# Softmax weights of four attentions: the scaling by reciprocal sums moves from VectorE into the transposing product

## The diff under test

The weights stay as the exponentials left them. VectorE takes the reciprocals of the row sums and makes from them, for each head, two 64x64 diagonals, one above the other on the 128 partitions (the product of an upper and a lower triangle of ones is the identity). TensorE multiplies each half of 64 queries of a 128x128 tile of weights by its diagonal, which transposes and scales it in one product; the halves go to two banks, and within a bank the tiles of both heads stand in a row, 64 columns each. The copy by ScalarE puts the halves side by side again. The semaphore probs_scaled now says that the diagonals are ready.

```diff
         def attention_turned(which, u):
 
-            return BIG[:, 16 + u % 2 * 2:18 + u % 2 * 2, :] if which == "odd" else WORK[:, 20 + u % 2 * 2:22 + u % 2 * 2, :]
+            two = BIG[:, 16 + u % 2 * 2:18 + u % 2 * 2, :] if which == "odd" else WORK[:, 20 + u % 2 * 2:22 + u % 2 * 2, :]
+            return two.rearrange("p b t -> p (b t)")
+
+        def turned_halves(ap):
+
+            return ap.rearrange("p (i h c) -> p h i c", h=2, c=HD)
+
+        QUERY_HALVES = [slice(HD * i, HD * i + HD) for i in range(2)]
+        BY_DIAGONALS = ("even", "odd", "mla", "na")
+
+        def sum_diagonals(which, u):
+
+            tile = {"even": BIG[:, 29, 0:TC], "odd": BIG[:, 24, TC:T], "mla": SPARE[:, 5, 0:TC], "na": SPARE[:, 6, 0:TC]}[which]
+            return tile[:, u % 2 * P:u % 2 * P + P].rearrange("p (b c) -> p b c", b=2)
...
+                    nt = len(key_tiles(which, pairs[u][1]))
                     for b in range(2):
-                        for i in range(len(key_tiles(which, pairs[u][1]))):
-                            mm = pe.transpose(pb[4 + b][:, tok(i)], attention_probs(which, u)[:, b, tok(i)], C("ident"))
+                        for i in range(nt):
+                            o = slice((b * nt + i) * HD, (b * nt + i + 1) * HD)
+                            for h, half in enumerate(QUERY_HALVES):
+                                weights = attention_probs(which, u)[half, b, tok(i)]
+                                if which in BY_DIAGONALS:
+                                    mm = pe.matmul(pb[4 + h][:, o], weights, sum_diagonals(which, u)[half, b, :], start=True,
+                                                   stop=True)
+                                else:
+                                    mm = pe.transpose(pb[4 + h][:, o], weights, C("ident")[half, half])
                     mm.then_inc(probs_turned, 1)
...
                             mm = pe.matmul(mix_bank(which, u)[HD * b:HD * b + HD, 0:P], attention_values(which, tile, ch),
-                                           attention_turned(which, u)[:, b, tok(i)], start=i == 0, stop=i == len(keys) - 1)
+                                           attention_turned(which, u)[:, tok(b * len(keys) + i)], start=i == 0,
+                                           stop=i == len(keys) - 1)
...
                 dve.reciprocal(st[:, 1, :], st[:, 4, :])
                 dve.drain()
+                if which in BY_DIAGONALS:
+                    for b in range(2):
+                        ins = dve.scalar_tensor_tensor(out=sum_diagonals(which, u)[:, b, :], in0=C("iu"), scalar=st[:, 1, b:b + 1],
+                                                       in1=C("il"), op0=ALU.mult, op1=ALU.mult)
+                    ins.then_inc(probs_scaled, 1)
+                    return
                 for b in range(2):
                     probs = attention_probs(which, u)[:, b, 0:nk]
                     ins = dve.tensor_scalar(probs, probs, st[:, 1, b:b + 1], None, ALU.mult)
...
-                    act.activation(attention_turned(which, u)[:, :, 0:nk], banks[:, 4:6, 0:nk], ACT.Copy).then_inc(turned_copied, 1)
+                    act.activation(turned_halves(attention_turned(which, u)[:, 0:2 * nk]),
+                                   banks[:, 4:6, 0:nk].rearrange("p h (i c) -> p h i c", c=HD), ACT.Copy).then_inc(turned_copied, 1)
```

More of the change, by code:

```diff
@@ L389, in build @@
         probs_ready = sem("probs_ready")
-        probs_scaled = sem("probs_scaled")
+        probs_scaled = sem("probs_scaled_or_diagonals_ready")
         probs_turned = sem("probs_transposed")
```

## The computation

```python
def attend(q, k, v):
    s = jnp.einsum('bqhgd,bkhd->bhgqk', q, k).astype(jnp.float32)
    p = jax.nn.softmax(s, axis=-1).astype(v.dtype)
    return jnp.einsum('bhgqk,bkhd->bqhgd', p, v)
```

## The kernel as it stood

| what | value |
|---|---|
| median of 3 runs | 2491.78 us (2486.28 to 2492.4) |
| the profiled execution, its own time | 2487.92 us |
| its span in the profile | 2486.1 us |
| TensorE busy, weight loads busy | 2385.2 us, 1922.4 us |
| VectorE, ScalarE, GpSimd busy | 1712.9, 1062.8, 380.5 us |
| share of TensorE in the chain that ended last | 83% |

### One profiled run, no edit

The page is one execution under the profiler, slowest core; times in us unless marked ns, Lnnn a source line. Parts: engine busy times, 40 slices in busy tenths (PEclk is TensorE's granted clock), DMA queues, the critical chain, the costliest instruction groups (busy, mean ns, idle before and its releaser), DMA issues.

```text
span 2486.1 us, 45211 instructions
## 1 busy us (share of the span) xinstructions
PE 2385.2 (96%) x17410; PEld 1922.4 (77%) x17410; DVE 1712.9 (69%) x2826; ACT 1062.8 (43%) x1748; POOL 380.5 (15%) x350
## 2 busy tenths in 40 slices
PE   6999999998888999999999999989999999999998
PEld 4888888866776878888788888767888885678877
DVE  3877787666565787778887763687777324776666
ACT  4232224356444622322523222475556334656354
POOL 2000001022444200000100001101002711211052
PEclk9999999999999999999999999999999999999999
DMA  7655663210000365566465553315564222113311
GB/s 294 225 194 191 194 201 125 93 39 3 4 4 19 104 215 194 192 194 203 144 216 193 191 176 99 109 38 161 186 184 138 90 97 91 31 52 128 117 45 52
DMA packets 89012, 324.76 MB, mean 131 GB/s; under 512 B 9888, under 2 KB 11040, under 8 KB 88096
## 3 DMA queue, kind: packets, MB, share of 16 engines
q1 hardware_dynamic: 86768, 310.15, 38.3%
q0 software_dynamic: 2096, 12.55, 1.5%
HBM read 321.49 MB, written 1.18 MB: 130 GB/s over the span
## 4 chain that ended last, share of the span: by engine, by line
PE 83%; DVE 8%; issue 3%; ACT 3%; DMA 1%; DVEq 1%; POOLq 0%; POOL 0%; ACTq 0%; SPq 0%
PE bank L522 20%; PE bank L523 20%; PE bank L524 20%; PE bank L532 5%; PE bank L533 3%; PE bank L1519 1%; DVE row_statistics L1577 1%; PE bank L1548 1%; PE bank L1530 1%; DMA projections<-stream_k 1%; DVE weights_hi_lo L427 1%; DVE work L1602 1%; PE bank L2414 1%; PE bank L1969 1%; PE bank L531 1%
## 5 line engine op out<-in xcount | busy, mean ns | idle before, releaser
L422 ACT ACTIVATE weights_hi_lo<-weight_ring 128x1024 fp32r<-128x1024 f32 (+1 forms) x338 | 352.2, 1042 | 992.0 <-PE bank L524 933.9
L522 PE MATMUL bank<-input_hi,weights_hi_lo 128*128 128x512 f32 (+1 forms) x1688 | 643.2, 381 | 12.3 <-DVE input_lo L866 4.5
L427 DVE TENSOR_TENSOR weights_hi_lo<-weight_ring,weights_hi_lo 128x1024 fp32r<-128x1024 f32 (+1 forms) x333 | 403.4, 1211 | 351.4 <-ACT weights_hi_lo L422 349.8
L523 PE MATMUL bank<-input_lo,weights_hi_lo 128*128 128x512 f32 (+1 forms) x1688 | 639.8, 379 | 0.0
L524 PE MATMUL bank<-input_hi,weights_hi_lo 128*128 128x512 f32 (+1 forms) x1688 | 639.5, 379 | 0.0
L522 PEld LDWEIGHTS bank<-input_hi,weights_hi_lo 128*128 128x128 f32 x1688 | 318.8, 189 | 79.0 <-issue 16.0
L524 PEld LDWEIGHTS bank<-input_hi,weights_hi_lo 128*128 128x128 f32 x1688 | 318.8, 189 | 59.6
L523 PEld LDWEIGHTS bank<-input_lo,weights_hi_lo 128*128 128x128 f32 x1688 | 318.8, 189 | 59.3 <-issue 0.7
L806 POOL TENSOR_TENSOR work<-work 128x512 f32<-128x512 f32 (+1 forms) x48 | 68.4, 1426 | 1225.2 <-ACT work L691 1224.3
L598 DVE CUSTOM_DVE_ANT_0 work<-weight_ring,extra_tiles 128x1024 f32<-128x1024 f32 x176 | 224.5, 1275 | 35.8 <-issue 13.2
L522 PE MATMUL bank<-hidden_hi_lo,weights_hi_lo 128*128 128x512 f32 x632 | 246.8, 390 | 0.0
(11 more groups left out here) (598 smaller groups left out, 3725.2 us busy)
## 6 DMA issues: line engine op xcount, KB each, us to landing
weight_ring<-stream_k SPq DMA_DIRECT2D x481, 512.0 KB, 3.4
weight_ring<-stream_f SPq DMA_DIRECT2D x64, 448.0 KB, 3.4
weight_ring<-stream_f SPq DMA_DIRECT2D x32, 512.0 KB, 3.7
projections<-stream_k SPq DMA_DIRECT2D x14, 512.0 KB, 6.5
extra_tiles<-condrows POOLq DMA_DIRECT2D x3, 1024.0 KB, 8.2
constants<-consts POOLq DMA_DIRECT2D x1, 2112.5 KB, 8.3
residual_stream<-xin SPq DMA_DIRECT2D x1, 2048.0 KB, 10.4
work<-nabias POOLq DMA_DIRECT2D x1, 2048.0 KB, 9.3
```

Of the source, the lines that this page charges most:

```text
L422: act.activation(split_place(place)[:, 0, 0:words], w[:, 0:words], ACT.Copy).then_inc(hi_ready, 1)
L427: eng.tensor_tensor(split_place(place)[:, 1, 0:words], ring[:, n % RING, 0:words], split_place(place)[:, 0, 0:words].bitcast(F32), ALU.sub ...
L522: pe.matmul(out, weights[:, 0, w], x_hi, start=first, stop=False)
L523: pe.matmul(out, weights[:, 0, w], x_lo, start=False, stop=False)
```

## Expected

TensorE was taken to set the pace outside four attention stages, VectorE to be busiest in three of them and TensorE in the third. Savings of 5, 6, 3.5 and 3.5 us took 2492 to 2474 us, between 2464 and 2486.

## On the chip

New time over old: 1.0096, so slower.

| | before | after |
|---|---|---|
| median | 2491.78 us | 2515.17 us (2512.89 to 2516.02) |
| ratio to before | | 1.0096, 95% interval 1.0084 to 1.0109 |
| span in the profile | 2486.1 us | 2513.4 us |
| TensorE busy, instructions | 2385.2 us, 17410 | 2426.7 us, 18466 |
| VectorE busy | 1712.9 us | 1696.9 us |

The change made the kernel slower by 23 us, 1.0% (0.8 to 1.1). VectorE did 16 us less, TensorE 41.5 us more, in 1056 more instructions.

The account below looks back on a forecast made before the run.

Parts of the forecast that it names:

- The form that the new products have: Attention transposing step: products of 64 rows and 64 columns, priced from the chunk products at 0.034 us each beyond the first's 0.22.
- forecast 13 us less of tensor work: TensorE in the four attentions: two halves cost 0.07 instead of 0.107 us, so 352 transposes save about 13 us.
- The opposite case: Transposing step: float32 product halves run in sequence, 16 taking 1.8 us instead of 1.09, giving 2510 us; any slowdown over 0.3%: 0.05.
- VectorE would do 20 us less: VectorE in the four attentions: diagonals instead of scaled weights save 0.45, 0.4 or 0.2 us a pair, some 20 over 56.
- estimate of 0.43: VectorE, each pair: two operations on 128x64 at 0.21 us each, 0.43 us a pair, estimated from 0.279 on 128x128.
- The lighter VectorE work is on the path of the first two attentions: Even and odd attention: less VectorE work shortens the stages by 5 and 6 us.
- 18 us in all: Whole kernel: savings of 5, 6, 3.5 and 3.5 us in the even, odd, third and last attention sum to 18 us.
- ScalarE, counted as close behind in the last attention only: Last attention: ScalarE, busy for 23 of 27 us, stands close behind, so the gain there is put at 3.5 us.

## Review

### Why the prediction was wrong

The main cause: a float32 product is not a float32 transpose. The changed kernel multiplies by a diagonal of reciprocals where it had transposed by the identity, so each operation runs as an ordinary float32 product, and the trace shows each as two instructions with a weight load each. A pair with 512 keys took 1.93 us in this step where it had taken 0.87 to 1.10, in the third attention (mla), where TensorE sets the pace. Replacing the transposes alone by products with the identity, in the kernel before, made it slower by 1.14% (2517.71 us beside 2488.94), and putting transposes back into the changed kernel, diagonals kept and the division left out, made it faster than the kernel before, 2482.17 us beside the same 2488.94. The change itself took 2515.17 us for 2491.78.

Point by point:

- **"The form that the new products have" costs 0.034 us each. This step failed.** The price was read from operations in the chunk products of the first mixer that have the same 64 rows, 128 weight columns and 64 moving columns, but which are transposes. In the changed kernel 32 instructions take 1.90 us, (1.90 - 0.27) / 31 = 0.053 each beyond the first's 0.27, two for a product: 0.105, three times the 0.034. A tile of 128x128 weights then costs 0.21 to 0.22 us instead of about 0.11, not 0.07. The forecast 13 us less of tensor work turned into 41.5 us more. For true transposes in halves the price was right: with those in place of the products TensorE was busy for 13.5 us less.
- **The opposite case was named, with a chance of 0.05 for any slower kernel.** It said that if the row halves of true products ran one after the other at 0.107 us each, 16 would take 1.8 us, some 35 us of tensor time, and the kernel would end at 2510. That is close to what came: 1.90 us for the 16, 2515 us for the kernel. But the number came out close by luck. The halves ran side by side, two instructions beginning together every 0.11 us, and each product needed two such steps. Full tiles as products, without any halves, needed two steps of 0.11 us too, so it is the form that doubles the work and not the split. That a float32 product is two instructions stood in the trace before, in the two rows below: sixteen products (L2407), in the function that the price of the transposes was read from, and two score products of the last attention (L1519).

```profile
596.75 0.70 PE L2407 MATMUL bank<-spare_tiles,work 64*64 64x64 f32 x32
2397.63 1.13 PE L1519 MATMUL bank<-projections 64*128 64x512 f32 x4
```

- **VectorE would do 20 us less.** It did 16 less. Two operations on 128x64 in a row took 0.48 us undisturbed, for an estimate of 0.43, and 0.62 to 1.50 in eight of the 56 pairs, where GpSimd was busy beside them, which the estimate had left out. The term was mis-sized by a fifth.
- **The lighter VectorE work is on the path of the first two attentions, worth 5 and 6 us.** It is there only as long as TensorE isn't. The windows that this was read from have TensorE busy for longer than VectorE in both (41.5 and 40.6 of 49 us, 60.9 and 57.7 of 68). With halves as products, the kernel took a ratio of 1.0095 with full scaling by VectorE and 1.0096 with diagonals: the saving bought nothing that the runs can tell. With halves as transposes it was 1.0007 with scaling and 0.9972 with diagonals, 9 us.
- **18 us in all.** Even with the transposing step at its assumed price, transposes in place of products, the measured gain was 7 us. ScalarE, counted as close behind in the last attention only, held TensorE for 10 us with transposes and diagonals, where it had been 1.7 in the kernel before.

The Trainium skill, "FP8 and Floating Point Precision", section "TensorE Precision Notes", says that true float32 makes four passes through the array. An estimate from that page, four passes of 128 columns at 2.4 GHz, is 0.213 us; the trace has 0.22 for the product of a full tile, in two steps of 0.11 (0.24 averaged over a group of eight), at a granted clock of 1.00 in that stage. For 64 columns the same estimate is 0.107, and there the trace does not agree: such a product also takes two steps of 0.11, and only because two of them run side by side is one's share 0.105. "TensorE: Matmul & The Clock Gate", section "Terms", in the Trainium skill also, names a transpose mode that it calls 4× faster for float32; here a half tile went from 0.105 us to 0.033, 3.2 times, and a full one from 0.118 × 2 to 0.117, 2.0 times (0.118 being (2.05 - 0.275) / 15 and 0.117 being (1.09 - 0.27) / 7), and these ratios are what holds for this kernel.

### What to carry to other kernels

A price can be taken over from another row only if the kind of operation is the same too: a trace calls transposes and products both MATMUL, in the same shapes, and what tells them apart is the count of instructions for each call in the program (one for a float32 transpose, two for a float32 product here). Folding a scaling into a float32 transpose changes its kind, so it trades work of a side engine for a doubling or more on TensorE; count what TensorE has to spare in that stage first. And of two cheaper steps in a ring of engines, one alone may bring nothing, as another engine in the ring sets the pace: cheaper transposes with the full scaling gave a ratio of 1.0007, both together 0.9972. The lighter VectorE work was tried without cheaper transposes only beside the dear product, where it changed nothing (1.0095 and 1.0096).

### What the runs showed of the hardware

- Transposes in row halves are cheaper than full ones: 16 halves of 64x128 in 0.71 us, 0.033 each beyond the first, beside 8 full ones in 1.09. The halves began two at a time every 0.06 us, the full ones one at a time every 0.11. As products the two shapes cost nearly the same per tile, 0.21 and 0.24 us over a whole group.
- The row halves of the products ran side by side, using different rows and different banks: two instructions began together every 0.11 us. With full tiles one began every 0.11 us. So a float32 product of 64 columns took as long a step as one of 128, both with 128 weight columns. In the kernel before, the float32 products with 64 weight columns and 64 moving ones (L2407) began four at a time every 0.06 us. This points to the weight columns, and so to the weight loads, as what sets the step of a product; no run tried it by itself.
- Two VectorE operations on 128x64 in a row took 0.48 us, and up to 0.93 us in the last attention and 1.50 in the first beside GpSimd work; a single one shows 0.28 us, as one on 128x128 does (0.279). The Trainium skill, "VectorE: DVE Perf Modes", section "The TRN2 errata", says that VectorE operations that read SBUF carry a fixed extra cost for each instruction, so that small ones suffer most; the trace agrees in that, as two scalings of 256 columns took 0.62 us and two of 512 took 0.88.
